# Carried-state products of two heads issued in turns in a gated linear attention step

**Profiler page.** How to read it: one execution, slowest core, us unless ns; L and a number is a source line. 1 busy time by engine, 2 the same in 40 slices (tenths; PEclk the granted TensorE clock), 3 DMA queues, 4 the chain that set the end, 5 groups by cost and what they waited for, 6 DMA issues and landing times.

```text
span 2175.5 us, 31934 instructions
## 1 busy us (share of the span) xinstructions
PE 2099.4 (97%) x12627; PEld 1995.7 (92%) x12627; DVE 1030.7 (47%) x2060; ACT 551.5 (25%) x893; POOL 120.1 (6%) x139
## 2 busy tenths in 40 slices
PE   6899999999999999989999898999999999999997
PEld 3799999999999999888898888999999999999996
DVE  4753344244334324556665775544434442444336
ACT  2521111111211111254545552411121112111213
POOL 2100000000000000111303211100000000000000
PEclk7999999999999999999999998999999999999998
DMA  9413212212321221143342423211111111111102
GB/s 349 132 55 91 74 38 82 77 49 67 96 58 48 87 77 39 40 117 87 97 117 81 114 78 89 65 57 39 58 39 39 57 40 40 42 54 39 58 1 83
DMA packets 204050, 160.15 MB, mean 74 GB/s; under 512 B 5378, under 2 KB 177273, under 8 KB 203977
## 3 DMA queue, kind: packets, MB, share of 16 engines
q1 hardware_dynamic: 203821, 159.16, 24.4%
q10 hardware_dynamic: 164, 0.09, 0.0%
HBM read 153.43 MB, written 5.91 MB: 73 GB/s over the span
## 4 chain that ended last, share of the span: by engine, by line
PE 85%; DVE 7%; ACT 3%; DMA 1%; issue 1%; POOL 1%; SPq 1%; POOLq 0%; DVEq 0%; ACTq 0%
PE bank L380 79%; PE bank L386 2%; DVE tmp L1059 1%; DVE mwl L1044 1%; DMA ai<-in_w_ada 1%; POOL tmp L989 1%; PE bank L605 1%; DVE hl L1079 1%; PE bank L602 1%; DVE xT L1106 1%; DVE yst L1196 1%; SPq L289 1%; PE bank L609 1%; PE bank L395 0%; DMA ws<-in_w_ffn_up 0%
## 5 line engine op out<-in xcount | busy, mean ns | idle before, releaser
L380 PE MATMUL bank<-hh,wh 128*128 128x384 f32 (+1 forms) x2112 | 698.0, 331 | 2.0 <-DVE wl L1044 1.3
L380 PE MATMUL bank<-hl,wh 128*128 128x384 f32 (+1 forms) x2112 | 692.6, 328 | 0.0
L380 PE MATMUL bank<-hh,wl 128*128 128x384 f32 (+1 forms) x2112 | 692.0, 328 | 0.0
L380 PEld LDWEIGHTS bank<-hh,wh 128*128 128x128 f32 x2112 | 397.8, 188 | 38.9 <-issue 36.1
L1133 DVE TENSOR_TENSOR tmp<-tmp,bank 128x384 f32<-128x384 f32 x132 | 70.2, 532 | 735.2 <-ACT tmp L778 735.2
L380 PEld LDWEIGHTS bank<-hl,wh 128*128 128x128 f32 x2112 | 397.8, 188 | 0.4 <-issue 0.2
L380 PEld LDWEIGHTS bank<-hh,wl 128*128 128x128 f32 x2112 | 397.8, 188 | 0.0
L778 ACT ACTIVATE tmp<-bank 128x384 f32<-128x384 f32 x132 | 62.5, 474 | 1201.5 <-PE bank L380 1201.5
L1106 DVE SCALAR_TENSOR_TENSOR xT<-bank,ada,xT 128x384 f32<-128x384 f32 (+1 forms) x552 | 310.7, 571 | 101.2 <-PE bank L380 98.6
L380 PE MATMUL bank<-ah,wh 128*128 128x384 f32 (+1 forms) x1056 | 346.3, 328 | 3.8 <-DVE al L1135 2.3
L380 PE MATMUL bank<-ah,wl 128*128 128x384 f32 (+1 forms) x1056 | 344.6, 326 | 0.0
(11 more groups left out here) (172 smaller groups left out, 1532.5 us busy)
## 6 DMA issues: line engine op xcount, KB each, us to landing
ws<-in_w_ffn_up SPq DMA_DIRECT2D x88, 512.0 KB, 4.7
ws<-in_w_in SPq DMA_DIRECT2D x51, 512.0 KB, 4.0
ws<-in_w_ffn_down SPq DMA_DIRECT2D x44, 512.0 KB, 4.2
aws<-in_w_ada SPq DMA_DIRECT2D x88, 256.0 KB, 2.8
ai<-in_w_ada SPq DMA_DIRECT2D x7, 2048.0 KB, 18.4
ws<-in_w_out SPq DMA_DIRECT2D x24, 512.0 KB, 3.8
out_y_p<-yst SPq DMA_DIRECT2D x8, 512.0 KB, 2.6
xin<-in_x_prompt SPq DMA_DIRECT2D x3, 512.0 KB, 6.4
```

What stands on the lines that cost most here:

```text
L380: mm = pe.matmul(out, l(k), r(k), start=(k == 0 and a == 0), stop=(k == depth - 1 and a == 2))
```

**Starting point.**

| What | Before |
| --- | --- |
| time, median of 3 | 2182.08 us |
| profiled execution, span | 2175.5 us |
| TensorE products (PE) busy | 2099.4 us, 97% |
| TensorE weight loads (PEld) busy | 1995.7 us, 92% |
| VectorE (DVE) busy | 1030.7 us, 47% |
| ScalarE (ACT) busy | 551.5 us, 25% |
| chain that ended last, TensorE | 85% |
| in it: L602, L605, L609 (output step) | 1% each |

**Reference program.**

```python
def gla_mixer(q, k, v, log_a, S0):        # 4 heads, dk 64, dv 128
    C = math.gcd(T, GLA_CHUNK)            # 64 for the prompt, 8 for a sample sequence
    ...
    b = jnp.cumsum(log_a, axis=3)
    q_in = q * jnp.exp(b) * (dk ** -0.5)
    k_in = k * jnp.exp(-b)
    k_dec = k * jnp.exp(b_last - b)
    att = jnp.where(mask, jnp.einsum('bhncd,bhnsd->bhncs', q_in, k_in), 0.0)
    o = jnp.einsum('bhncs,bhnse->bhnce', att, v)
    upd = jnp.einsum('bhnsd,bhnse->bhnde', k_dec, v)
    ...
    def step(S, xs):
        dec, u = xs
        return dec[..., None] * S + u, S
    S_fin, S_prev = lax.scan(step, S0, (...))
    o = o + jnp.einsum('bhncd,bhnde->bhnce', q_in, S_prev)
```

**Modification.** The two heads of a pair (0 and 1, then 2 and 3) have their value products issued one behind the other. Their carried-state products then alternate: the first chunk or sequence of the even head, the same of the odd head, then the next. Each product's operands, place and accumulation flags are the same as before.

```diff
-                for h in range(HEADS):
-                    r = slice(DK * (h % 2), DK * (h % 2) + DK)
-                    ob = ps[5 + h % 2][:, P * (h // 2):P * (h // 2) + w]
-                    pe.matmul(ob, vs[:, p, DV * h:DV * (h + 1)], attS[:, h, 0:w], start=True, stop=False)
+                def ob(h):
+                    return ps[5 + h % 2][:, P * (h // 2):P * (h // 2) + w]
+
+                for h2 in range(2):
+                    pair = (2 * h2, 2 * h2 + 1)
+                    for h in pair:
+                        pe.matmul(ob(h), vs[:, p, DV * h:DV * (h + 1)], attS[:, h, 0:w], start=True, stop=False)
                     if t < 8:
                         for a in range(2):
-                            mm = pe.matmul(ob[:, GC * a:GC * (a + 1)], S[r, (2 * t + a) % 3, h // 2, :],
-                                           qs[r, h // 2, P * p + GC * a:P * p + GC * (a + 1)], start=False, stop=(a == 1))
+                            for h in pair:
+                                r = slice(DK * (h % 2), DK * (h % 2) + DK)
+                                mm = pe.matmul(ob(h)[:, GC * a:GC * (a + 1)], S[r, (2 * t + a) % 3, h2, :],
+                                               qs[r, h2, P * p + GC * a:P * p + GC * (a + 1)], start=False, stop=(a == 1))
                     else:
                         for s in range(NSEQ):
-                            mm = pe.matmul(ob[:, TSEQ * s:TSEQ * (s + 1)], S0[r, h // 2, s, :],
-                                           qs[r, h // 2, P * p + TSEQ * s:P * p + TSEQ * (s + 1)], start=False, stop=(s == NSEQ - 1))
+                            for h in pair:
+                                r = slice(DK * (h % 2), DK * (h % 2) + DK)
+                                mm = pe.matmul(ob(h)[:, TSEQ * s:TSEQ * (s + 1)], S0[r, h2, s, :],
+                                               qs[r, h2, P * p + TSEQ * s:P * p + TSEQ * (s + 1)], start=False, stop=(s == NSEQ - 1))
                 mm.then_inc(g_o, 1)
```

**After the run.** New time over old: 0.9886, so faster.

The kernel after the change takes 2155.77 us (median of 4 runs, 2153.28 to 2158.94) against 2181.86 us of the runs of before beside them (2180.16 to 2182.96). The ratio of the runs is 0.9886, with a 95% interval of 0.9873 to 0.9899: 24.9 us less, 22.0 to 27.7 us.

What follows compares the result with a forecast made beforehand. TensorE was taken to bound the kernel where the change acts. 9.3 us (prompt steps) plus 5.8 to 7.8 us (sample step) made 15 to 17 us, less 1.5 us, to 2167 us, 8 in 10 between 2161 and 2176 us.

Steps and rivals of the forecast that it cites:

- the overlap: Prompt steps: the second head of each of 16 pairs hides behind the first, saving 0.58 us each, 9.3 us in all.
- a clock argument for the sample step alone: Sample step: equal loads take twice as long in its second half, as the clock fell; 7.8 us if it ends before.
- the deduction: 1.5 us taken off the summed gain for pairs that overlap incompletely and for waits on VectorE's weight splits that then show.
- the sample step's range: Sample step: half of 11.7 us of state products goes, 5.8 us, or 7.8 us if it ends before the clock falls.
- The rival: Output steps: halves share 128 columns, nothing overlaps; about 78 more head changes add 4.7 us, to 2187 us; slower: 0.04.

**Why the prediction was right in direction and wrong in size.**

**The main cause.** The carried-state products of a lower-half and an upper-half head run side by side, because no 128-row value product stands between the two heads any more. In a prompt step the eight records of two heads (two for each product) take 0.59 us from their first start to what follows, where one head's four took 0.58 us before. Of the gain of 24.9 us (0.9886, 0.9873 to 0.9899) the eight prompt steps give about three quarters: with the change in them alone the kernel gained 19.2 us, with the change in the sample step alone 6.5 us. When turns were taken between heads of the same half, in alternating banks, the records did not overlap (17.6 us busy instead of 10.6 us) and only 9.2 us were gained.

**Right: the overlap, and its size in the prompt steps.** The prediction said that the second head of a pair would hide behind the first, 0.58 us for each of 16 pairs, 9.3 us. The traces show 1.16 us for two heads one behind the other before and 0.59 us for both after, so 2 x (1.16 - 0.59) = 1.14 us a step, 9.1 us in eight. After the change records start 0.007 us apart in the two halves, and 0.11 us apart inside one half. The Trainium skill, TensorEngine Tiling (Array Packing), Key Properties, says that different tiles of the array can load weights and multiply in parallel; the traces agree.

**Wrong: what makes the overlap possible.** The prediction credited the turns, and did not see that the moved value product is the part that counts in the prompt steps. With the value products grouped and the state products head by head the kernel gained 20.1 us (0.9908, 0.9882 to 0.9934), and its prompt steps took 2.37 us, as with turns (2.36 us, 3.91 us before). Turns shorten only the sample step, where a head has sixteen records and just four of them overlapped without turns; that step then took 11.9 us instead of 5.7 us, most of it at the lower clock (mean 0.61 instead of 0.84). What they add to the whole kernel, 3.6 us between the medians, is not clear of noise. The prediction also had TensorE work in order; between the two halves it did not, since without turns both heads' records started together. At full clock a state record is followed by the next of its half after 0.11 us, and the last one by a value product after 0.20 us. The Trainium skill, TensorEngine Tiling (Array Packing), Key Properties, says that changing the tiling mode drains TensorE; the traces fit that, and no run isolates it.

**Wrong: two terms that were put at nothing.** They carry the miss. The value products themselves cost less when four records stand together: 14.9 to 10.6 us busy, 0.40 us a step or 3.2 us in start-to-start time. The other is the granted clock: behind three of eight prompt steps of the kernel before, it stood for a while at 1.2 instead of 2.4 GHz (mean 0.72 to 0.75), after 3.9 us in which TensorE went to and fro between 128-row and 64-row products. The distance to the next step was 1.5 us longer each time, 4.5 us in all. After the change the step is 2.4 us long, and no prompt step is followed by a fall. Between the other steps the profile after loses 0.4 us against the one before, from the third step to the fourth because the clock fell there (mean 0.98 instead of 1.00). The prediction used a clock argument for the sample step alone.

**The sample step and the deduction.** The prediction gave the sample step 5.8 to 7.8 us; it fell from 13.4 to 5.7 us, by 7.6 us. It took off 1.5 us for incomplete overlap and for VectorE's weight splits. Overlap is complete, and the splits took nothing visible: TensorE's idle time ahead of the layer's projection products that ended with a split is 8.0 us after and 8.3 us before. But from ScalarE's squares of the output to the first product of the output projection it takes 15.0 us after the change and 13.3 us before: 1.6 us given back, the right amount for another reason, which is luck. VectorE waits there for GpSimd's last window sum, which ends 8.0 us behind the squares instead of 6.0 us, because the sums did not get shorter with the step. The lower clock behind the step (mean 0.50 instead of 0.72) is not the cause: with turns between heads of the same half the clock was as low there (0.50), and the stretch took 13.3 us.

**The sum.** 9.1 + 3.2 + 4.5 + 7.6 - 1.6 = 22.8 us. With the 0.4 us that are lost between the other steps it is 22.4 us, as much as the two profiles differ by from the first output step to the end, and it lies inside the interval of the measured gain (22.0 to 27.7 us). The prediction's 14.9 us to 2167 us misses 3.2 and 4.5 us of it, and some more by where it stood in the sample step's range. The remaining 2.5 us between 22.4 and 24.9 us are inside the spread and are not assigned.

**The rival.** That nothing overlaps, since both halves share all 128 columns, and each of 78 changes of head costs 0.06 us, to 2187 us, is refuted: the records after the change start in pairs 0.007 us apart. Its 0.06 us comes from a mean distance of 0.145 us that already holds the change of head; inside a head the trace has 0.11 us, and 0.20 us to the next head's value product, so that the difference is 0.09 us.

**Open.** What brings the clock down behind an output step was not isolated. That no fall follows an overlapping prompt step held in 24 of 24 cases, and a fall followed in 6 of 16 steps of the old order, in one profile of each kernel; and the clock fell between other steps in kernels of either order. That the unprofiled runs gained this term too is likely but not shown: with the change in the prompt steps alone the gain was 13.5 to 25.1 us (95%), more than the 12.3 us by which the steps themselves got shorter.

**What to carry to other kernels.**

Half-height products of the two row halves overlapped on TensorE here even when they were issued head by head, as long as the runs were short (all four records of a run, but four of sixteen) and no full-height product stood between them; look for the full-height product that separates them first, and take turns where the runs are long. When a stretch of TensorE work is made denser, read the granted clock behind it as well as in it: here the falls that went away behind the prompt steps were worth half as much as the overlap there. When a step on the way to a common end gets shorter, ask what else has to end there: GpSimd's sums, which had not been last, took a fifth of the sample step's gain back. A step's slot, from its first start to that of what follows, prices such a change better than one line's busy time.

**What the runs showed of the hardware.**

TensorE starts products of one half of its rows ahead of products of the other half that come earlier in the program: with eight records issued as four and four, they started in pairs 0.013 us apart, which I read as one record of each half, since records of one half never started less than 0.1 us apart. That TensorE takes its work in program order, as the description of the kernel before has it, is thus too strong between the halves. The Trainium skill, TensorE: Matmul & The Clock Gate, The mechanism, says that products start and end strictly in program order and that only weight loads are pulled ahead; this trace differs from it, and the measurement decides. The reach was short: with sixteen and sixteen records, the second run began when the first was at its thirteenth.
